# Dividing the expert sums of three items between VectorE, by token, and TensorE, by fours of tokens

**Trace summary.** One profiled execution on the slowest core, in us unless ns is written; L12 is line 12 of the kernel. 1 busy time (PEld: TensorE's weight loads), 2 busy tenths in 40 slices (PEclk: granted clock), 3 DMA queues, 4 the chain that ended last, 5 costly groups with the idle time before them and its releaser, 6 DMA issues.

```text
span 3345.7 us, 23941 instructions
## 1 busy us (share of the span) xinstructions
PE 2192.0 (66%) x7260; PEld 765.3 (23%) x7260; DVE 2166.7 (65%) x5654; ACT 306.1 (9%) x657; POOL 2069.9 (62%) x2196
## 2 busy tenths in 40 slices
PE   8366776557644774688955376657895627564498
PEld 6112322112212121123312122212331212110122
DVE  4868488758777767635387967864618797636500
ACT  3100111101000001010101000000010010000000
POOL 1565665666666665566665656666666665666665
PEclk9698888778877987789977687878997868776699
DMA  6799998999999999999998999999999999999998
GB/s 248 286 365 332 368 363 329 378 379 343 373 368 339 367 374 409 410 400 365 364 362 324 385 337 359 368 365 383 360 356 343 349 365 332 384 373 377 380 375 326
DMA packets 331693, 1201.37 MB, mean 359 GB/s; under 512 B 40999, under 2 KB 41385, under 8 KB 329516
## 3 DMA queue, kind: packets, MB, share of 16 engines
q0 software_dynamic: 313344, 1140.99, 89.8%
q1 hardware_dynamic: 16988, 49.42, 3.9%
q10 hardware_dynamic: 1232, 9.44, 0.7%
HBM read 1188.82 MB, written 10.87 MB: 359 GB/s over the span
## 4 chain that ended last, share of the span: by engine, by line
DVE 26%; POOL 25%; issue 15%; another core or an unknown queue 15%; PE 13%; DMA 5%; ACT 1%; DVEq 0%; ACTq 0%; POOLq 0%
POOL rows L691 25%; DVE rows L1732 11%; PE acc L1208 7%; DVE psB L1405 4%; DMA rows<-in_expert_v,idsT 2%; DMA rows<-in_expert_u,ids 2%; PE psB L1143 1%; DVE work L1493 1%; DVE work L1486 1%; DVE work L1483 1%; PE psA L1056 1%; DVE work L1527 1%; DVE work L1533 1%; DVE work L1539 1%
## 5 line engine op out<-in xcount | busy, mean ns | idle before, releaser
L1208 PE MATMUL acc<-rows,strip 128*32 128x512 f32 x4352 | 1394.8, 658 | 462.9 <-DMA rows<-in_expert_v,idsT 305.0
L1732 DVE CUSTOM_DVE_ANT_0 rows<-rows,psH 128x1024 f32<-128x1024 f32 x1088 | 1288.3, 1218 | 336.2 <-DMA rows<-in_expert_u,ids 227.6
L691 POOL DMA_INDIRECT rows<-in_expert_v,idsT x1088 | 1030.6, 947 | 619.6 <-issue 273.0
L691 POOL DMA_INDIRECT rows<-in_expert_u,ids x1088 | 1024.1, 941 | 604.0 <-issue 326.0
L1208 PEld LDWEIGHTS acc<-rows,strip 128*32 128x32 f32 x4352 | 338.7, 116 | 1431.8 <-issue 955.0
L1405 DVE SCALAR_TENSOR_TENSOR psB<-zbuf,chan,psB 128x128 f32<-128x128 f32 (+1 forms) x827 | 202.8, 328 | 21.3 <-DVE psB L1405 16.6
L999 PE MATMUL psA<-w_out_sb,hT 128*128 128x512 f32 x288 | 153.8, 680 | 47.2 <-issue 35.1
L1039 PE MATMUL psB<-w_in_sb,hT 128*128 128x512 f32 x288 | 143.8, 649 | 56.9 <-DVE hT L1386 31.1
L1143 PE MATMUL psB<-w_q_sb,hT 128*128 128x512 f32 x288 | 142.0, 643 | 57.9 <-issue 37.5
L1739 DVE TENSOR_TENSOR x_out<-acc,x_out 128x1024 f32<-128x1024 f32 x10 | 12.2, 1222 | 248.9 <-PE acc L1208 176.6
L1056 PE MATMUL psA<-w_in_sb,hT 128*128 128x512 f32 x288 | 141.5, 646 | 1.7 <-DVEq L1573 1.7
(11 more groups left out here) (227 smaller groups left out, 1403.9 us busy)
## 6 DMA issues: line engine op xcount, KB each, us to landing
rows<-in_expert_u,ids POOLq DMA_INDIRECT x1088
rows<-in_expert_v,idsT POOLq DMA_INDIRECT x1088
w_in_sb<-in_w_in SPq DMA_DIRECT2D x4, 2176.0 KB, 30.7
w_out_sb<-in_w_out SPq DMA_DIRECT2D x2, 4096.0 KB, 18.6
w_q_sb<-in_w_q SPq DMA_DIRECT2D x2, 4096.0 KB
x_out<-x_mid SPq DMA_DIRECT2D x10, 512.0 KB
w_in_sb<-in_w_in ACTq DMA_DIRECT2D x2, 2176.0 KB, 22.8
x_mid<-x_mix SPq DMA_DIRECT2D x8, 512.0 KB
```

The costliest lines, as they stand in the source:

```text
L691: nc.gpsimd.indirect_dma_start(out=rows[:, j, :], out_offset=None, in_=table[:, :], in_offset=bass.IndirectOffsetOnAxis(ap=index, axis=0))\
L1208: last = nc.tensor.matmul(acc[LS * a:LS * (a + 1), half:half + 512], strip[:, first:first + LS], rows[:, at % RING, half:half + 512], star ...
L1732: nc.vector.tensor_tensor_reduce(rows[:, j, :], rows[:, j, :], psH[:, :], 1.0, 0.0, ALU.mult, ALU.add, dots[:, r:r + 1]).then_inc(s_free[j ...
```

**Old kernel.**

| | before |
|---|---|
| time, median of 3 runs | 3340.63 us (3337.84 to 3342.18) |
| span of the profiled execution | 3345.7 us |
| PE (TensorE) busy | 2192.0 us, 66% |
| DVE (VectorE) busy | 2166.7 us, 65% |
| POOL (GpSimd) busy | 2069.9 us, 62% |
| queue of the gathers, q0 | 1140.99 MB, 89.8% of 16 DMA engines |
| memory traffic, mean | 359 GB/s |
| chain that ended last | DVE 26%, POOL 25%, issue 15%, another core or an unknown queue 15%, PE 13%, DMA 5% |

**Reference program.**

```python
def peer(h, w_q, sub_keys, expert_u, expert_v):
    ...
    gates = jax.nn.softmax(best_s.astype(jnp.float32), axis=-1).astype(h.dtype)
    ...
    def expert_block(args):
        xb, idb, gtb = args
        act = jax.nn.gelu(jnp.einsum('td,thkd->thk', xb, expert_u[idb]), approximate=False)
        return jnp.einsum('thk,thkd->td', gtb * act, expert_v[idb])

def reference(...):
    for l in range(DEPTH):
        m, a, b, c = mixer(rms_norm(xp, g_mix[l]), ...)
        xp = xp + m
        xp = xp + peer(rms_norm(xp, g_ffn[l]), w_q[l], sub_keys[l], expert_u[l], expert_v[l])
        ...                                            # the same for the samples xs
    y_prompt = rms_norm(xp, g_final)
```

**Patch.** Of items 3 and 6, the last 32 of each token's 128 picks are gathered by token (a new kind of fetch, "w", with the index columns of the u gathers, from `expert_v`), and VectorE adds each buffer, times its column of coefficients, to `x_out` (`add_picks`). They run in ticks 13 to 26 of stages 4 and 7. The other 96 picks of each token are gathered by fours of tokens and summed by TensorE, in 96 gathers in place of 128. Of item 9, 64 picks go to VectorE, in stage 10, and the other 64 to TensorE: 48 gathers in stage 9 as before, and 16 in place of 80 in stage 10. The load of `x_out` for item 9 moves from tick 20 of stage 10 to tick 0. The number of gathers and their bytes stay the same. The strip's layout changes between items of the two kinds, so ScalarE clears it at each change (`clear`) and lays out four blocks for a group of an item by fours, where it laid out one.

```diff
@@ -38,6 +38,9 @@
+SHARED = {3: 3, 6: 3, 9: 2}
+
+
 ORDER = [(0, 0), (0, 1), (0, 2), (0, 3), (0, 4), (1, 0), (1, 1), (1, 4), (1, 2), (1, 3)]
@@ -47,11 +50,13 @@
 V_ALONE = [2, 2, 2, 2, 3, 3, 3, 3, 7, 8, 7, 7, 5, 2, 3, 2, 3, 2, 4, 2, 2, 2, 2, 2, 6, 6, 2] + [4] * 8 + [2, 0, 4, 4, 2, 2, 2]
+V_SHARED = [2, 2, 2, 2, 3, 3, 3, 3, 7, 8, 7, 7, 2] + [0.75] * 11 + [1.25, 1.25, 1] + [4] * 8 + [2, 0, 4, 4, 2, 2, 2]
+W_WEIGHT = [0] * 13 + [2] * 12 + [4, 4] + [0] * 15
 V_LATE = [3, 3, 3, 5] + [5] * 10 + [3, 3, 3]
...
 V_LIGHT = [1] * 8 + [4] * 4 + [0.5] * 13 + V_LATE
-V_OWN = {0: V_QUARTERS[0], 1: V_QUARTERS[1], 2: V_CONV, 3: V_LIGHT, 4: V_ALONE, 5: V_SHORT, 6: V_LIGHT, 7: V_ALONE, 8: V_SHORT}
+V_OWN = {0: V_QUARTERS[0], 1: V_QUARTERS[1], 2: V_CONV, 3: V_LIGHT, 4: V_SHARED, 5: V_SHORT, 6: V_LIGHT, 7: V_SHARED, 8: V_SHORT}
@@ -60,18 +65,20 @@
           2: [(0, 25, 1, 96, 128), (29, 42, 2, 0, 56)],
-          3: [(0, 25, 2, 56, 84), (25, 35, 2, 84, 128)], 4: [(0, 36, 3, 0, 128), (37, 42, 4, 0, 14)],
+          3: [(0, 25, 2, 56, 84), (25, 35, 2, 84, 128)], 4: [(0, 36, 3, 0, 96), (37, 42, 4, 0, 14)],
           5: [(1, 14, 4, 14, 32), (29, 42, 5, 0, 56)],
-          6: [(0, 25, 5, 56, 84), (25, 35, 5, 84, 128)], 7: [(0, 36, 6, 0, 128), (37, 42, 7, 0, 14)],
+          6: [(0, 25, 5, 56, 84), (25, 35, 5, 84, 128)], 7: [(0, 36, 6, 0, 96), (37, 42, 7, 0, 14)],
           8: [(1, 14, 7, 14, 32), (29, 42, 8, 0, 56)], 9: [(0, 25, 8, 56, 128), (29, 42, 9, 0, 48)],
-          10: [(0, 42, 9, 48, 128)]}
+          10: [(0, 42, 9, 48, 64)]}
+
+W_PLAN = {4: (13, 27, 3, W_WEIGHT), 7: (13, 27, 6, W_WEIGHT), 10: (0, 42, 9, [1] * 42)}
...
           ("norm", 6, (9, 8), (9, 10)), ("norm", 7, (9, 14), (9, 16)), ("both", 8, (9, 18), (9, 27)),
-          ("both", 9, (10, 20), (11, 0))]
+          ("both", 9, (10, 0), (11, 0))]
@@ -162,6 +169,12 @@
+    def by_fours(v):
+        return v < QUARTERED or v in SHARED
+
+    def sums(v):
+        return SPICK * SHARED[v] if v in SHARED else width(v)
+
     def u_at(n, tick):
@@ -172,6 +185,12 @@
+    def w_at(n, tick):
+        if n not in W_PLAN:
+            return []
+        t0, t1, v, weight = W_PLAN[n]
+        return [("w", v, r) for r in share(weight, t0, t1, sums(v), picks(v), tick)]
+
     def merged(some, others):
@@ -182,7 +201,7 @@
     FETCHES = opening() + [key for n in range(ITEMS + 1) for tick in range(0 if n else 6, TICKS)
-                           for key in v_at(n, tick) + u_at(n, tick)]
+                           for key in v_at(n, tick) + u_at(n, tick) + w_at(n, tick)]
     AT = {key: i for i, key in enumerate(FETCHES)}
@@ -196,15 +215,15 @@
     def last_v(v):
-        return "v", v, width(v) - 1
+        return "v", v, sums(v) - 1
     def place(v, i):
-        return i % 4, i % LS // 4 if v < QUARTERED else i // 4
+        return i % 4, i % LS // 4 if by_fours(v) else i // 4
...
         a, b = place(v, i)
-        return SPICK * (i // LS) + 8 * a + b if v < QUARTERED else per_band(v) * a + b
+        return SPICK * (i // LS) + 8 * a + b if by_fours(v) else per_band(v) * a + b
@@ -216,7 +235,7 @@
-    GROUPS = [(v, g) for v in range(ITEMS) for g in range(width(v) // GROUP)]
+    GROUPS = [(v, g) for v in range(ITEMS) for g in range(sums(v) // GROUP)]
@@ -677,6 +696,8 @@
                     table, index = eu, ids[:, i:i + 1]
+                elif kind == "w":
+                    table, index = ev, ids[:, i:i + 1]
                 else:
@@ -827,6 +848,12 @@
+            def clear(v, g, k):
+                if g < 2 and v and by_fours(v) != by_fours(v - 1):
+                    for q in range(0, 1) if by_fours(v) else range(1, COPIES):
+                        step(nc.scalar.copy(laid_off(q)[:, k % 2 * GROUP:(k % 2 + 1) * GROUP], strip[:, 0:GROUP]))
+                    settle()
+
             def lay_out_quarter(v, g):
@@ -834,10 +861,11 @@
                     done(act, ("v", u, GROUP * (ahead + 1) - 1))
+                clear(v, g, k)
                 for q in range(COPIES):
...
                     dst = laid_off(q)[r, k % 2 * GROUP:(k % 2 + 1) * GROUP].rearrange("p (b a) -> p b a", a=4)
-                    src = coefT[r, v, LS * part:LS * (part + 1)].rearrange("p (a b) -> p b a", a=4)
+                    src = coefT[r, v % 2, LS * part:LS * (part + 1)].rearrange("p (a b) -> p b a", a=4)
                     step(nc.scalar.copy(dst, src[:, 2 * g4:2 * g4 + 2, :]))
@@ -848,10 +876,7 @@
                     done(act, ("v", u, GROUP * (before + 1) - 1))
-                if v == QUARTERED and g < 2:
-                    for q in range(1, COPIES):
-                        step(nc.scalar.copy(laid_off(q)[:, k % 2 * GROUP:(k % 2 + 1) * GROUP], strip[:, 0:GROUP]))
-                    settle()
+                clear(v, g, k)
                 dst, src = laid[:, k % 2 * GROUP:(k % 2 + 1) * GROUP], coefT[:, v % 2, 0:width(v)]
@@ -932,7 +957,7 @@
                     for v, g in groups_at(n, tick):
-                        if v < QUARTERED:
+                        if by_fours(v):
                             lay_out_quarter(v, g)
@@ -1171,7 +1196,7 @@
                     pe.wait_ge(s_idf, upto(m))
-                    if m < QUARTERED:
+                    if by_fours(m):
                         for part in range(QUARTERS):
@@ -1188,7 +1213,12 @@
                 pe.wait_ge(s_coef, weighed(n))
-                turn_tile(n, psH, coef).then_inc(s_cturn, 1)
+                if n in SHARED:
+                    for part in range(QUARTERS):
+                        last = turn_quarter(psH[:, LS * part:LS * (part + 1)], coef, part)
+                else:
+                    last = turn_tile(n, psH, coef)
+                last.then_inc(s_cturn, 1)
@@ -1202,8 +1232,8 @@
                     a, b = place(v, i)
-                    first = (k % 2 * GROUP + i % GROUP + 1) * LS - 1 - (QUARTERS * b if v < QUARTERED else b)
-                    start, stop = i < 4, i + 4 >= width(v)
+                    first = (k % 2 * GROUP + i % GROUP + 1) * LS - 1 - (QUARTERS * b if by_fours(v) else b)
+                    start, stop = i < 4, i + 4 >= sums(v)
                     for half in (0, 512):
@@ -1732,9 +1762,29 @@
+            def add_picks(v, r):
+                j = AT["w", v, r] % RING
+                if r == sums(v):
+                    dve.wait_ge(s_coef, weighed(v))
+                    dve.wait_ge(s_xo, moved(1 + next(i for i, (what, u, _, _) in enumerate(X_PLAN) if u == v and what != "norm")))
+                else:
+                    done(dve, ("w", v, r - 1))
+                landed(dve, ("w", v, r))
+                nc.vector.scalar_tensor_tensor(out=x_out[:, :], in0=rows[:, j, :], scalar=coef[:, r:r + 1],
+                                               in1=x_out[:, :], op0=ALU.mult, op1=ALU.add).then_inc(s_free[j], 1)
+
+            def take(key):
+                kind, m, r = key
+                if kind == "u":
+                    take_row(m, r)
+                else:
+                    add_picks(m, r)
+
             def take_sums(i, v):
...
                 done(dve, last_v(v))
+                if v in SHARED:
+                    done(dve, ("w", v, picks(v) - 1))
                 dve.wait_ge(s_xo, moved(i + 1))
@@ -1776,23 +1826,23 @@
                         final_norm(v)
-                    picked = u_at(n, tick)
+                    picked = u_at(n, tick) + w_at(n, tick)
                     for part in weighed_at(n, tick):
...
                                 if picked:
-                                    take_row(n, picked.pop(0)[2])
+                                    take(picked.pop(0))
                             weigh(n, part)
...
                             if picked:
-                                take_row(n, picked.pop(0)[2])
+                                take(picked.pop(0))
                     if n + 1 < ITEMS:
...
                             if picked:
-                                take_row(n, picked.pop(0)[2])
-                    for _, _, r in picked:
-                        take_row(n, r)
+                                take(picked.pop(0))
+                    for key in picked:
+                        take(key)
```

**Forecast.** TensorE and the gathers were taken to share the limit where the change acts, so gain came only from faster gathers: 3340.6 - 8 (last stage) - 10 (stages 4 and 7) + 3 (strip), about 3326 us, range 3298 to 3370.

**After the run.** The kernel needs nearly the same time, 0.33% more.

The changed kernel took 3345.51 us, median of 20 runs (3330.92 to 3361.53), beside 3334.22 us for the kernel before (20 runs, 3326.18 to 3342.18). The ratio is 1.0033, with a 95% interval of 1.0021 to 1.0045: slower by a third of a per cent, where 3326 us and "faster" were forecast.

What follows compares the result with a forecast made beforehand.

Steps and rivals of the forecast that it cites:

- The gain that was to outweigh any such cost: Faster gathers with TensorE relieved: 8 us less in the last stage, 10 us less in stages 4 and 7 together.
- clearing and laying out the strip: Work of an idle ScalarE on the coefficient strip, predicted to cost some 3 us.
- 1.45 us a gather were to fall to 1.42: Stages 4 and 7: quicker pace over 174 gathers each, 5 us a stage, 10 us in all.
- TensorE's 172 busy of 200 us: Stage 4 (166 us in stage 7): TensorE taken to share the limit with the gathers, issued 1.45 us apart.
- The last 80 issues were to go from 1.50 us each to 1.40: Last stage: the last 80 gather issues, put at about 1.50 us each, quicken to 1.40, saving 8 us.
- an estimated start of these issues near 3211 us: Last stage: with 13 buffers the last 80 issues start when 92 sums are left, and end at 3330.6.
- The reading that the memory had room: Last stage: memory moves 363 GB/s, against 410 GB/s in the stretch before, where TensorE was no brake.
- Passes of VectorE over two SBUF operands hold up GpSimd's issues: Strongest way to the other side: held-up issues bring the time near 3375 us; slower was given 0.30.
- falling into step: Reason to doubt the hold-up: passes 1.37 us apart leave an issue of 1.24 us room to fit.
- Its 0.6 us for each of 64 passes less 16 us: Hold-up's cost in the last stage, less slack; each of the other 64 passes costs 0.3 us with no gain.

**Why the prediction was wrong.**

The kernel became 0.33% slower (ratio 1.0033, 1.0021 to 1.0045), about 11 us, where 3326 us, some 15 us less than the 3340.6 us of the three runs known then, had been forecast. The one cause that the runs isolate is a step that the forecast priced at nothing: **the coefficients of a divided item are turned by fours, by 16 small matmuls in place of one transposition, and TensorE's sums start late.** With that turning undone alone (one transposition, and ScalarE's copies lay the blocks) the changed kernel took 3336.35 us, ratio 1.0005 (0.9988 to 1.0022), 9 us less than the 3345.51 us of the change as made; a second pair, both with VectorE's sums in PSUM, went from 1.0031 to 1.0012. The intervals within each pair meet; the two pairs together say about 8 us, give or take 5 (an estimate from the four intervals). The gain that was to outweigh any such cost did not come: in the stages where items 3 and 6 are summed relieving TensorE hardly made the gathers faster, and a wait at the end of these stages took back more than that.

**The forecast's only cost was clearing and laying out the strip, 3 us of an idle ScalarE: the step that failed worst.** It looked at the strip and passed over the turning ahead of it. In the last stage, from VectorE's weighing of item 9's coefficients to the last addition to `x_out`, ScalarE could copy the turned coefficients 10.4 us after TensorE had begun to turn them, and the first sum came 12.3 us after the weighing, 3.4 us before the change. That lies on the path: the 13 buffers were full of gathered rows, and GpSimd stood for 6.97 us. With the one transposition the first sum came after 5.8 us and the stage took 181.2 us in place of 186.8: 5.6 of the 9 us are seen in that stage. In stages 3 and 6 the same turning ran between the sums of other items; there ScalarE's copy came 6.4 us (1398.0 to 1404.4) and 6.0 us after TensorE's first of these matmuls, against 0.4 us before. These two stages, each from its first issue of a gather to that of the next stage, did not get longer by it: stage 3 took 307.0 us in the changed kernel and 305.4 us with the one transposition, stage 6 took 284.7 and 289.9 us. So only the late start of the last stage is seen on the path.

The profile hides this cost if it is read by busy time. TensorE's line says 0.69 us for all the matmuls of the turning in the last stage; the wait of the reader says 10.4 us:

```profile
3146.68 0.69 PE L981 MATMUL psH<-ident,gates 128*32 128x32 f32 x32 [24.79 <-DVE gates L1754]
...
3157.11 0.27 ACT L840 COPY coefT<-psH 128x128 f32<-128x128 f32 x1 [7.89 <-remote]
```

The trace of the kernel before showed the price already. Item 1 is gathered by fours there, and its row numbers are turned by 16 such matmuls; VectorE, which copies them, stood 6.10 us:

```profile
488.65 0.29 DVE L1565 TENSOR_SCALAR idsT<-psA 128x128 uint32<-128x128 f32 x1 [6.10 <-remote]
```

The change turns the row numbers of items 3, 6 and 9 in this way too. VectorE stood 10.13, 7.25 and 8.70 us for them, 1.93, 0.22 and 0.22 us before. No run put this back alone. The stages in which it happens (2, 5 and 8) took 319.6, 306.4 and 309.4 us, before 321.7, 308.8 and 308.1, so at most a small cost shows.

The Trainium skill, in "Perfetto Trace Analysis", section "Tensor Engine Instruction (MATMUL, LD_WEIGHTS)", says that the profiler works out a matmul's end from its size and does not observe it, "so the TE profile time is a model, not a measurement". The 0.69 us against the 10.4 us until the reader agree with it.

**With TensorE relieved, 1.45 us a gather were to fall to 1.42 in stages 4 and 7, 10 us in all: wrong.** The 160 gathers from the first v of item 3 (of item 6) took 236.6 (236.1) us before and 233.5 (234.3) us after, and with VectorE's passes cut to one column, so that neither engine had the work, 235.7 (235.9) us. TensorE's 172 busy of 200 us were taken for a limit beside the gathers; it was not the one that set their pace. What little was gained was lost behind these 160 gathers, in stage 4 at least: up to the first gather of the next stage it took 263.4 us, 256.4 before. Stage 7 took 253.5, 259.4 before, but a single trace says little here. Over twelve such stages in the six traces with these items divided the mean is 261.8 us (253.5 to 266.1), over the four without it is 258.0 us (255.0 to 261.2): 3.8 us a stage lost where 5 were to be gained. In stage 4 item 3's last addition came 257.0 us after its first v gather, 250.0 before (item 6's in stage 7 after 246.2, 253.0 before). Item 4's sums wait for it, and GpSimd for the buffers they free:

```profile
1692.50 1.23 DVE L1789 TENSOR_TENSOR x_out<-acc,x_out 128x1024 f32<-128x1024 f32 x1 [0.25 <-DVE ids L1578]
1697.67 0.94 POOL L712 DMA_INDIRECT rows<-in_expert_v,idsT  x1 [9.85 <-PE acc L1238]
```

The addition was late in this trace as VectorE, which does it behind item 5's routing, stood still in that routing. Its waits there, first before (us 1661 to 1692), then after (1653 to 1693); columns are total, times, longest:

```profile
DVE x_out L1739 <- remote: 1.2, 1, 1.2
```

```profile
DVE work L1539 <- remote: 2.8, 1, 2.8
DVE best L1520 <- DVE best L1520: 2.3, 2, 1.3
DVE best L1510 <- DVE work L1543: 1.1, 1, 1.1
```

In this routing and the one of stage 7, idle stretches over 0.35 us summed to 0.8 to 4.2 us in the four stages without division (two traces) and 0 to 11.3 us, 6.4 on average, in the twelve with it, also where the passes were cut to one column. What VectorE waits for there the profile doesn't show; that it comes with the division in most of the stages is seen, its mechanism stays open. With items 3 and 6 alone divided the kernel took 1.0013 (0.9997 to 1.0029) of the time before.

**The last 80 issues were to go from 1.50 us each to 1.40, 8 us less: mis-sized, at both ends.** Read off the timeline they stood 1.436 us apart already. With the passes' hold-up removed they came to 1.368, and with no passes to speak of to 1.382, while TensorE was busy 21.39 of 50 us. The 1.50 came from an estimated start of these issues near 3211 us; the first of them is at 3217.19. So 4 or 5 us were gained at best in any run (79 x 0.054 or 0.068), and as made the distance was 1.454. The reading that the memory had room was right: with the hold-up and the late start both undone 57 issues on end stood 1.24 us apart, and the memory moved 409 to 410 GB/s over 56 us. What kept the mean at 1.37 to 1.38 were one or two waits of 4.5 to 7.2 us for a buffer; around the longest the memory moved only 265 GB/s for 14 us. Why they come is open.

**Passes of VectorE over two SBUF operands hold up GpSimd's issues (named as the way to a slower kernel, put at 3375 us): the mechanism is right, its share was over-rated, and falling into step was half right.** Its 0.6 us for each of 64 passes less 16 us, and 0.3 us for each of the other 64, come to 42 us, or 3382 us; 3375 us holds only with the 8 us of the last stage still gained. The issues of the new gathers took 1088 ns, and 939 with the sums in PSUM; among the last 80 the mean was 1.13 us in place of 0.94, 15 us in sum. With the passes kept but one of their operands in PSUM this is gone, which shows the cause. A stretch of the timeline shows the step that was hoped for, one issue each 1.32 us with a hold-up of 0.08 us:

```profile
3275.60 1.02 POOL L712 DMA_INDIRECT rows<-in_expert_v,ids  x1 [0.30 <-issue]
3276.92 1.02 POOL L712 DMA_INDIRECT rows<-in_expert_v,ids  x1 [0.30 <-issue]
3278.25 1.01 POOL L712 DMA_INDIRECT rows<-in_expert_v,ids  x1 [0.30 <-issue]
...
3291.43 1.71 POOL L712 DMA_INDIRECT rows<-in_expert_v,idsT  x1 [0.30 <-issue]
```

Where a gather for TensorE comes between, it breaks (the last line). But most of these 15 us only replaced waits for a buffer: with the sums in PSUM the last stage fell by 4.3 us, not much more than the 3.6 us between two traces of the same last stage, and the whole kernel stayed at 1.0031 (1.0012 to 1.0050). With both costs mended (sums in PSUM and one transposition) the last stage took 177.3 us, 3.7 less than before the change, and the kernel was still at 1.0012 (1.0001 to 1.0024).

The Trainium skill, in "SBUF — State Buffer", section "Who interferes with whom", says that a VectorE instruction with two SBUF inputs contends with a GpSimd instruction that reads SBUF. The 1088 ns against 939 agree with it, as the gather's issue reads its row numbers from SBUF.

What is left open: the medians say 11 us. The traces show 5.8 us in the last stage (186.8 us, 181.0 before), of which the late start is 5.6, and 7.7 us in stages 4 and 7 together, as means over all traces; that their sum is above 11 is within the scatter. Of the 9 us that the one transposition gave back by the medians the remaining 3 are not located. Why VectorE stands idle in the routing, and so why stage 4 ends late, no run shows.

**What to carry to other kernels.**

Moving work off an engine pays only where that engine sets the pace. In stages 4 and 7 an 86% busy TensorE beside a memory at 0.97 share was no limit, and cutting the moved work almost to nothing gave the gathers no speed. In the last stage, where it was busy 48.73 of 50 us, it was one, but the relief, 4 or 5 us of issues, was smaller than the new start-up. Price the change of layout that a division brings, step by step from producer to first consumer: here one transposition became 16 matmuls, in front of a full ring, and the same 16 matmuls stood in the trace of the kernel before, with their reader's wait beside them. And price small matmuls by when their reader starts, not by their busy time.

**What the runs showed of the hardware.**

- 16 fp32 matmuls with 32 moving columns and 32 output partitions each (32 records in the trace) took 10.4 us until ScalarE could read them, after TensorE had idled 24.8 us, at a granted clock of 0.50 (the 1.2 GHz level; window 3146 to 3157). Item 1's in the kernel before took 7.0 us until VectorE read them. One 128 by 128 transposition at the same level was read by ScalarE within 2.4 us (3145.95 to 3148.39).
- The number of small matmuls is not the whole of it: the four 32 by 32 ones that turn the samples' coefficients in the kernel before began at 1547.34, and ScalarE, idle for the last 5.65 us, read them at 1557.63, 10.3 us later.
- A gather's issue that falls into a VectorE pass over two SBUF operands ends about 0.8 us after the pass does: 1.71 us for the issue at 3149.90, beside a pass from 3149.52 to 3150.80. With one operand in PSUM the issues kept their 0.94 us.
- GpSimd's gathers of 512 KB, issued 1.24 us apart, ran 57 on end at 409 to 410 GB/s beside VectorE's passes with one operand in PSUM. In the kernel before, with TensorE at 48.01 of 50 us, the memory moved 367 GB/s.
- VectorE's pass costs the same from PSUM as from SBUF: 1289 and 1286 ns for 128 by 1,024 fp32.
